# A transformer block with three mixers: a new order at three seams (the start, the way into the feed-forward, the last store)

## What was changed

It does three things. At the start, the token tile that was loaded behind the tenth block of `w_ada` is loaded one block later; tiles 4 to 7 are loaded one by one and squared between ScalarE's other work; a square root on two numbers is put ahead of the first squares; and the first turned tiles stand one block later on TensorE. At the seam, VectorE multiplies the last tile's accumulator by the gate row before its root is known, and the root goes into the residual sum; the low parts of first-step weights 6, 4 and 5 move to GpSimd, which waits for the last residual sum before the first of them; the sums and parts of the last two tiles are taken together, on VectorE and ScalarE. At the end, the last tile is finished and stored in two halves.

```diff
@@ -275,16 +277,17 @@
                                      (sub_g[:], io["sub_g"])):
                         sp.dma_start(dst, src).then_inc(small_in, 16)
                     sp.dma_start(spare[:, 0:4 * HD], io["da_lambda"].to_broadcast([P, 4 * HD])).then_inc(small_in, 16)
-                if i in (7, 8, 9, 10):
-                    t = i - 7
+                if i in TOKENS_BEHIND:
+                    t = TOKENS_BEHIND.index(i)
                     sp.dma_start(xt[0][:, t, :], xv[:, t, :]).then_inc(x0_in[t], 16)
             for j in range(4):
                 sp.wait_ge(x0_in[j], 16)
                 sp.dma_start(v_raw[:, 2 * j:2 * j + 2, :], io["w_v"][:, 2 * j:2 * j + 2, :]).then_inc(wv_in[j], 16)
-            sp.wait_ge(ada_used, ADA)
-            sp.dma_start(xt[1][:], xv[:, 4:8, :]).then_inc(x_in[1], 16)
+            for j in range(4):
+                sp.wait_ge(ada_used, ADA - 3 + j)
+                sp.dma_start(xt[1][:, j, :], xv[:, 4 + j, :]).then_inc(x1_in[j], 16)
             sp.wait_ge(turned, 8)
-            sp.dma_start(xt[2][:, 0:2, :], cv).then_inc(x_in[2], 16)
+            sp.dma_start(xt[2][:, 0:2, :], cv).then_inc(ctx_in, 16)
 
             def store_v(t):
                 sp.wait_ge(v_copied, 2 * t + 2)
@@ -395,7 +398,7 @@
                     mm = pe.transpose(row_bank(k)[:, 2 * P + 2 * j:2 * P + 2 * j + 2], rows[:, k % 2, j * P:(j + 1) * P], ident[0:2, 0:2])
                 mm.then_inc(row_turned, 1)
 
-            BETWEEN = {13: 0, 14: 1, 15: 2}
+            BETWEEN = {14: 0, 15: 1}
             pe.wait_ge(silu_ready, 1)
             for k in range(KC):
                 if k >= 4:
@@ -412,8 +415,9 @@
                     pe.wait_ge(small_in, 80)
                 if k:
                     turn_rows(k - 1)
+            transposes(2)
+            turn_rows(KC - 1)
             transposes(3)
-            turn_rows(KC - 1)
 
             def value(t, k):
                 tok = slice(t * P, (t + 1) * P)
...
@@ -494,16 +498,16 @@
 
         @block.scalar
         def _(act):
-            def statistics(c):
+            def square(t):
+                c = t // 4
+                j = t - CH[c][0]
+                act.wait_ge(*((x0_in[j], 16), (x1_in[j], 16), (ctx_in, 16))[c])
+                if t:
+                    act.wait_ge(sq_done, t)
+                act.activation(junk, xt[c][:, j, :], ACT.Square, accum_out=ss[:, t:t + 1]).then_inc(sq_done, 1)
+
+            def root(c):
                 a, b = CH[c][0], CH[c][-1] + 1
-                if c:
-                    act.wait_ge(x_in[c], 16)
-                for t in CH[c]:
-                    if c == 0:
-                        act.wait_ge(x0_in[t], 16)
-                    if t:
-                        act.wait_ge(sq_done, t)
-                    act.activation(junk, xt[c][:, t - a, :], ACT.Square, accum_out=ss[:, t:t + 1]).then_inc(sq_done, 1)
                 act.wait_ge(mean_ready, c + 1)
                 act.activation(rs[:, a:b], ss[:, a:b], ACT.Sqrt).then_inc(rs_ready, 1)
 
@@ -555,21 +559,32 @@
             act.activation(econd[:], cond[:], ACT.Exp, scale=-1.0).then_inc(e_ready, 1)
             act.wait_ge(lam_dots, 1)
             act.activation(lamd[:, 2:4], lamd[:, 0:2], ACT.Exp).then_inc(lam_exp, 1)
+            act.wait_ge(lam_exp, 1)
+            act.activation(rs[:, 0:2], lamd[:, 2:4], ACT.Sqrt).then_inc(table_ready, 1)
+            act.wait_ge(table_ready, 1)
             def v_weight_hi(k):
                 act.wait_ge(wv_in[k // 2], 32)
                 act.activation(v_hi[:, k, :], v_raw[:, k, :], ACT.Copy).then_inc(vh_ready[0], 1)
 
-            statistics(0)
+            for t in CH[0]:
+                square(t)
+            root(0)
             modulate(0)
             modulate(1)
             for u in range(2, 6):
                 v_weight_hi(2 * (u - 2))
                 modulate(u)
+                if u >= 4:
+                    square(u)
             modulate(6)
+            square(6)
+            square(7)
             modulate(7)
-            statistics(1)
+            root(1)
             values(0)
-            statistics(2)
+            for t in CH[2]:
+                square(t)
+            root(2)
             values(1)
             modulate(8)
             modulate(9)
@@ -797,10 +812,13 @@
                 v.tensor_scalar(A[:, k, :], ps[:, 2:4], scale_b[:, k:k + 1], norm_g[:, 0, k:k + 1], ALU.add, ALU.mult)\
                  .then_inc(ab_ready, 1)
 
-            def statistics(c):
+            def mean(c):
                 a, b = CH[c][0], CH[c][-1] + 1
                 v.wait_ge(sq_done, b)
                 v.tensor_scalar(ss[:, a:b], ss[:, a:b], 1.0 / D, EPS, ALU.mult, ALU.add).then_inc(mean_ready, 1)
+
+            def normalise(c):
+                a, b = CH[c][0], CH[c][-1] + 1
                 v.wait_ge(rs_ready, c + 1)
                 ch.link(v.reciprocal(rs[:, a:b], rs[:, a:b]))
                 for t in CH[c]:
@@ -848,7 +866,8 @@
             for k in range(4):
                 copy_rows(k + 1)
                 modulation(k)
-            statistics(0)
+            mean(0)
+            normalise(0)
             copy_rows(5)
             modulation(4)
...
@@ -864,9 +883,11 @@
             for k in range(3, KC):
                 unit(k)
                 v_weight_lo(k - 1)
+            mean(1)
             v_weight_lo(7)
-            statistics(1)
-            statistics(2)
+            normalise(1)
+            mean(2)
+            normalise(2)
             for u in range(8, 16):
                 unit(u)
...
         ORDER0 = (0, 3, 1, 2, 4, 6, 5)
...
@@ -2288,24 +2313,25 @@
             pe.wait_ge(fw_lo_ready, PRODUCTS + 1)
             pe.wait_ge(full_ready, KC * LAST)
             mm = product(0, 1)
-            pe.wait_ge(w0_lo, w0_at(1))
-            pe.wait_ge(part_lo, 2 * FH - 1)
+            pe.wait_ge(*w0_lo_of[1])
+            pe.wait_ge(part_lo, 5)
             pe.wait_ge(taken, TL)
             product(1, 0).then_inc(prod0, 1)
-            pe.wait_ge(w0_lo, w0_at(2))
-            pe.wait_ge(part_lo, 2 * FH)
+            pe.wait_ge(*w0_lo_of[2])
+            pe.wait_ge(part_lo, 6)
             product(2, 0).then_inc(prod0, 1)
-            pe.wait_ge(w0_lo, w0_at(4))
+            pe.wait_ge(*w0_lo_of[4])
             pe.wait_ge(t_lo_ready[T2], 1)
             product(4, 0, lambda k: pe.wait_ge(t2b_lo_ready, k // 2 + 1)).then_inc(prod0, 1)
-            pe.wait_ge(w0_lo, w0_at(6))
+            pe.wait_ge(*w0_lo_of[6])
             pe.wait_ge(z_ready, 1)
             product(6, 0, lambda k: pe.wait_ge(t_lo_ready[T4], k + 1)).then_inc(prod0, 1)
-            pe.wait_ge(w0_lo, w0_at(5))
+            pe.wait_ge(*w0_lo_of[5])
             product(5, 0, lambda k: pe.wait_ge(t_lo_ready[B22], k + 1)).then_inc(prod0, 1)
             pe.wait_ge(prod0, PRODUCTS)
...
@@ -2332,12 +2358,13 @@
                     act.wait_ge(acc_done, t - 1)
                 act.activation(m_hi[t % 2][:], m[:, :, t * P:(t + 1) * P], ACT.Copy).then_inc(m_hi_ready, 1)
 
-            def square(t):
+            def square(t, between=lambda: None):
                 act.wait_ge(acc_done, t + 1)
                 if t:
                     act.wait_ge(ss_ready, 2 * t)
                 act.activation(junk[:], psum[:, 2 * (t % 2) * HALF:2 * (t % 2 + 1) * HALF], ACT.Square,
                                accum_out=ss[:, t % 2, 0:1]).then_inc(ss_ready, 1)
+                between()
                 act.wait_ge(mean_ready, 2 * t + 1)
                 act.activation(rs[:, t % 2, 0:1], ss[:, t % 2, 0:1], ACT.Sqrt).then_inc(root_ready, 1)
 
@@ -2420,10 +2447,8 @@
             first_weight_hi(6)
             first_weight_hi(1)
             first_weight_hi(2)
-            square(LAST)
-            first_weight_hi(4)
-            first_weight_hi(5)
-            modulate(LAST - 1, 0, 5)
+            square(LAST, lambda: modulate(LAST - 1, 0, 2))
+            modulate(LAST - 1, 2, 5)
             act.wait_ge(prod0, prod0_at(0))
             act.wait_ge(taken, TL)
             act.activation(t1, banks[0], ACT.Copy).then_inc(t1_ready, 1)
@@ -2431,10 +2456,14 @@
             act.sem_inc(fw_hi_ready, PRODUCTS)
             weight_hi(1, 1, 0)
             modulate(LAST - 1, 5, KC)
-            t1_hi(LAST - 1)
+            modulate(LAST, 0, KC // 2)
+            act.wait_ge(last_sums, 1)
+            act.activation(t1_part[0][:, :, two_first], h2[:, 0:KH, two_first], ACT.Copy).then_inc(part_hi, 1)
+            act.wait_ge(last_sums, 2)
+            act.activation(t3_part[0][:, :, two_first], h2[:, 0:KH, two_second], ACT.Copy).then_inc(part_hi, 1)
+            first_weight_hi(4)
             act.wait_ge(t2_sum, 2)
             t_part_hi(T2, slice(0, KH), slice(0, HALF // 2))
-            t3_hi(LAST - 1)
 
...
@@ -2484,11 +2513,9 @@
                 weight_hi(p + 1, q + 1, 6)
 
             every, far = slice(0, KH), slice(HALF // 2, HALF)
-            modulate(LAST, 0, KC // 2)
-            t1_hi(LAST)
-            t3_hi(LAST)
```

(108 more changed lines are left out.)

## What the kernel has to compute

```python
def modulate(x, g, shift, scale):
    return rms_norm(x, g) * (1 + scale) + shift

def reference(...):
    mod_x = jnp.split((jax.nn.silu(c) @ w_ada[l] + b_ada[l])[:, None, :], 6, axis=-1)
    ...
    h = modulate(x, norm_g[l, 0], mod_x[0], mod_x[1])
    qa, ka, va, u, qw, kw, vw, gate = split_mixer_inputs(h @ w_in[l])
    ...
    ya = diff_attention(qa, ..., lam, da_subln_g[l], lam_init)
    yb = multiscale_pool(u, pool_w[l], pool_scale[l])
    yc = window_sink_attention(qw, kw, vw, kwc, vwc, wa_sink[l])
    mix = merge_branches(ya, yb, yc, gate, w_branch[l], w_out[l])
    x = x + mod_x[2] * rms_norm(mix, norm_g[l, 1])
    h2 = modulate(x, norm_g[l, 2], mod_x[3], mod_x[4])
    x = x + mod_x[5] * rms_norm(swiglu(h2, w_ffn_in[l], w_ffn_out[l]), norm_g[l, 3])
```

## Where the time went without the edit

| What | Before |
|---|---|
| median of 3 runs | 1778.73 us (1776.87 to 1779.0) |
| the profiled execution: its own time | 1778.41 us |
| the profiled execution: span in the trace | 1776.4 us |
| TensorE matmul busy | 1737.5 us (98%) |
| VectorE / ScalarE / GpSimd busy | 1222.7 (69%) / 804.2 (45%) / 766.7 us (43%) |
| 0 to 42 us: TensorE busy | 35.59 us |
| 42 to 75 us: TensorE busy | 31.53 of 33 us |
| 1125 to 1160 us (the seam): TensorE busy, granted clock | 30.23 of 35 us, 0.95 |

### One profiled run, no edit

The page is one execution under the profiler, slowest core; times in us unless marked ns, Lnnn a source line. Parts: engine busy times, 40 slices in busy tenths (PEclk is TensorE's granted clock), DMA queues, the critical chain, the costliest instruction groups (busy, mean ns, idle before and its releaser), DMA issues. The chain is left out here.

```text
span 1776.4 us, 25757 instructions
## 1 busy us (share of the span) xinstructions
PE 1737.5 (98%) x9180; PEld 1479.4 (83%) x9180; DVE 1222.7 (69%) x1719; ACT 804.2 (45%) x1576; POOL 766.7 (43%) x494
## 2 busy tenths in 40 slices
PE   8999999999998999999999999899999999999998
PEld 6997888888887999899988878778888888888886
DVE  3528688879958999778843366875666566576766
ACT  3525333434637888656520145633333333344453
POOL 1407677776633899420022242465555555400000
PEclk9999999999999999999999999999999999999999
DMA  8333333445767665512034242233223323386734
GB/s 329 106 103 123 115 119 143 156 153 182 265 172 210 170 146 137 151 33 72 1 143 160 89 166 84 83 106 120 94 94 127 121 94 128 114 278 208 253 102 177
DMA packets 98375, 249.86 MB, mean 141 GB/s; under 512 B 12257, under 2 KB 25953, under 8 KB 98146
## 3 DMA queue, kind: packets, MB, share of 16 engines
q1 hardware_dynamic: 98274, 248.52, 41.9%
HBM read 183.07 MB, written 65.41 MB: 140 GB/s over the span
## 5 line engine op out<-in xcount | busy, mean ns | idle before, releaser
L736 POOL TENSOR_TENSOR ring<-raw_w,ring 128x512 fp32r<-128x512 f32 x120 | 186.9, 1575 | 139.9 <-ACT ring L607 139.8
L78 PE MATMUL psum<-h_hi,ring 128*128 128x512 f32 x400 | 156.8, 392 | 3.0 <-ACT z L653 2.0
L80 PE MATMUL psum<-h_hi,ring 128*128 128x512 f32 x400 | 156.4, 391 | 0.0
L79 PE MATMUL psum<-h_lo,ring 128*128 128x512 f32 x400 | 156.2, 391 | 0.0
L78 PE MATMUL psum<-u_slot 128*128 128x512 f32 x308 | 120.5, 391 | 0.9 <-DVE u_slot L2933 0.7
L80 PE MATMUL psum<-u_slot 128*128 128x512 f32 x308 | 120.2, 390 | 0.0
L79 PE MATMUL psum<-u_slot 128*128 128x512 f32 x308 | 119.9, 389 | 0.0
L607 ACT ACTIVATE ring<-raw_w 128x512 fp32r<-128x512 f32 x120 | 72.5, 625 | 101.0 <-DVE raw_w L895 32.3
L1386 DVE TENSOR_REDUCE mx<-psum 128x1 f32<-128x1280 f32 x64 | 95.1, 1486 | 6.8 <-PE psum L1272 6.0
L1319 ACT ACTIVATE e<-psum,neg_m 128x1280 f32<-128x1280 f32 x64 | 85.0, 1328 | 31.2 <-DVE neg_m L1387 31.2
L2532 POOL TENSOR_TENSOR cut_lo<-i_raw,cut_hi 128x512 fp32r<-128x512 f32 x44 | 66.8, 1520 | 59.2 <-ACT cut_hi L2387 59.2
(11 more groups left out here) (412 smaller groups left out, 5219.0 us busy)
## 6 DMA issues: line engine op xcount, KB each, us to landing
raw_w<-in_w_pairs SPq DMA_DIRECT2D x40, 512.0 KB, 4.6
qk_dram<-room SPq DMA_DIRECT2D x26, 512.0 KB, 3.6
room<-in_w_ada SPq DMA_DIRECT2D x24, 512.0 KB, 5.4
gates_dram<-ost SPq DMA_DIRECT2D x24, 512.0 KB, 3.0
b_g<-gates_dram SPq DMA_DIRECT2D x8, 1536.0 KB, 7.5
stage<-in_w_ff SPq DMA_DIRECT2D x22, 512.0 KB, 5.9
i_raw<-in_w_ff SPq DMA_DIRECT2D x22, 512.0 KB, 4.8
f_dram<-h SPq DMA_DIRECT2D x22, 512.0 KB, 3.3
```

What stands on the lines that cost most here:

```text
L78: pe.matmul(out, sh, mh, start=first, stop=False, skip_group_check=onto)
L79: pe.matmul(out, sh, ml, start=False, stop=False, skip_group_check=onto)
L80: return pe.matmul(out, sl, mh, start=False, stop=last, skip_group_check=onto)
L736: pool.tensor_tensor(w_lo[i], source(p, i), w_hi[i].bitcast(F32), ALU.subtract).then_inc(w_lo_ready, 1)
```

## A guess before measuring

TensorE, busy in 98% of the span, was taken as the bound, so only idle stretches could be won: 1.0 + 1.7 + 0.5 = 3.2 us, from 1778.7 to about 1775.5 us, with 1772.3 to 1778.2 for 8 times in 10.

## Timing with the edit

Run time stayed within half a per cent, up by 0.30%.

The change made the kernel slower: 1783.06 us (median of 11 runs) against 1779.0 us (median of 11), a ratio of 1.0030 with a 95% interval of 1.0022 to 1.0037.

What follows compares the result with a forecast made beforehand.

Steps and rivals of the forecast that it cites:

- 1.0 us won at the seam: Way into the feed-forward: TensorE's waits of 2.0 and 1.6 us go in part, VectorE limits the gain to 1.0 us.
- 1.7 at the start: Kernel start: 0.9 us of weight waits and most of 1.2 us for normalised tokens can go; 1.7 us counted.
- 0.5 at the end: Kernel end: last operation of 1.28 us halved, half the tile sent 0.6 us sooner, last transfer half as long; 0.5 us.
- The path: At the seam: TensorE, once ahead, runs into VectorE, busy without a break from 1143.38 us until the second step's weights at 1151.14.
- The length of VectorE's list: At the seam: keeps the last sums and parts, gains one weight sum, starts only 0.4 to 1.5 us earlier.
- the way to the other side: GpSimd's cuts stretch VectorE's operations and extra squares delay the start's modulations: near 1780 us; slower by over 0.2%: chance 0.04.
- The copy of the first product: At the seam: TensorE waits 2.0 us for it; reading the accumulator before its root brings it about 1.5 us earlier.
- The next step's first product: At the seam: about 3 us earlier, as GpSimd no longer has tile 6's half sums ahead of that weight.
- All named waits: At the start: of 5.8 us for weights, 0.9 can go (4.9 stays), and most of 1.2 us for normalised tokens.

## Looking back

### Why the prediction was wrong

It forecast 1775.5 us, by three terms: 1.0 us won at the seam, 1.7 at the start, 0.5 at the end. In the traces the seam cost 3.2 us, the start cost 0.2 to 2.3, and the end gave 0.4. The measured 1783.06 us lies outside the range of 1772.3 to 1778.2, on the other side of the 1779.0 us before.

**The main cause: GpSimd holds VectorE off at the seam.** From the first feed-forward product to the output stage the kernel took 433.7 us before and 436.9 after, and with the seam's part of the change alone also 436.9 (ratio 1.0025). The change moved GpSimd's low parts of the sixth tile 5.3 us earlier, gave it three weight cuts, and so laid six of its operations over VectorE's sums and subtractions. Five of these then took 1.7 to 2.3 us instead of 0.7 to 1.2, and a group of five low parts 4.7 instead of 3.6. That is 6.5 us of overlap where the kernel before had 3.7. Alone, the three weight cuts take VectorE 0.7 us each, 2.0 in all; beside VectorE on GpSimd they cost it 1.1 us each, 3.3 in all. VectorE came 3.3 us later to the weights of the second feed-forward step, and in the traces of all nine kernels that were run the output stage began 407.1 or 407.2 us behind that moment, whether TensorE's clock had fallen at the seam or not. With nearly all these GpSimd cuts left out, made narrow or moved, and VectorE's list unchanged, the stretch fell to 432.4 us and the ratio to 1.0003.

**The step that failed at the seam.** The path was right: TensorE's gains run into VectorE, which must first reach the second step's weights. The length of VectorE's list was wrong. The prediction said that VectorE's list "is hardly shorter" and "starts only 0.4 to 1.5 us earlier", so that 1.0 us remained. It priced the list by durations before, as if GpSimd's new places changed none of them. It named the mechanism (GpSimd's cuts beside VectorE's operations "stretch" them, about 1780 us) as the way to the other side, but gave it 0.04. The trace of before already had such stretched operations (1.78 us for a cut that takes 0.69), so 1.1 us for each new overlap could have been put into the sum. Two cuts narrowed to 8 of 128 columns gave back 1.7 us of the 3.2 in the trace. In the Trainium skill, "SBUF — State Buffer", section "SBUF: two separate sides" says that VectorE and GpSimd share one pair of ports, held for a whole instruction by the one that starts first, and that a VectorE operation with two SBUF inputs contends with a GpSimd operation that reads SBUF. The trace agrees: a weight sum narrowed to 32 elements, a size that takes 0.18 us alone, took 1.26 us and ended 0.05 us behind GpSimd's cut.

**The copy of the first product.** It was to come 1.5 us earlier; TensorE's wait for it only fell from 2.0 to 1.8 us. VectorE did read the accumulator before its root was known. But the two weight sums ahead of it took 1.79 and 1.68 us under GpSimd's earlier low parts, ScalarE's cuts waited for them, and the last square began 1.3 us behind the first product's start instead of 0.6 us ahead of it. With GpSimd made to wait for these two sums, the square began 1.9 us sooner and TensorE's wait was 0.7 us. The next step's first product came 2.1 us earlier against the first one, where 3 was forecast; the gain was lost again before the products of token parts.

**The start.** All named waits went (0.9 us for weights, 1.2 for normalised tokens), but 1.7 us were not won. Turned one block later, the tiles reach VectorE later, and VectorE, in its own order, copies the last modulation row only behind them: a new wait of 2.6 us, which the prediction didn't look for. The value products began at 42.4 us instead of 40.9. In five of the six traces with the new places TensorE ran part of the value products at the lower clock (0.91 granted over 20 us), and the first key product came at 122.1 to 123.1 us instead of 120.8; in three traces with the old places the clock stayed up. With the tiles back at their old places the wait was 0.2 us and the key product came at 120.1 us. The changes at the start and the end alone took 1.0007 of the time before, with an interval (0.9997 to 1.0017) that holds 1, so the start's loss is shown by traces only.

**The end.** Right: 0.4 us from the last matmul to the end of the span, for a forecast of 0.5.

The stretches add up: 3.2 us at the seam, 0.2 (profiled) to 1.6 us (the start and the end alone) at the start, less 0.4, is 3.0 to 4.4 us; the medians differ by 4.1. The two profiled executions themselves differ by 1.7 us, since the stretch between the first key product and the seam, where the kernels are alike, was 1.3 us shorter in the change's trace: the lower clock seen around 160 us before is absent there. How the part of the seam's 3.2 us beyond the two narrowed cuts is shared among the other collisions was not separated: an added GpSimd wait took two of them away and set another in their place.

### What to carry to other kernels

Work given to an idle GpSimd isn't free while VectorE runs a chain of two-input subtractions that TensorE waits for: look at what VectorE does in the same microseconds, add the whole stretch (here 1.1 us each), and place such cuts where VectorE reads PSUM or waits. A cut that takes VectorE 0.7 us can cost it more from GpSimd (here 1.1) than on its own list. A wait that delays GpSimd can simply move the collision to the next operation, so check the whole chain. When a transpose or another small producer is moved on one engine, follow the in-order lists of the engines behind it to the next thing that TensorE needs.

### What the runs showed of the hardware

A VectorE subtraction that begins beside a running GpSimd cut isn't slowed in proportion to its size: it ends at most about its own length after GpSimd's operation does. A weight sum of 512 elements ended 0.54 us after it (1134.12 and 1133.58 us, in the change), and one narrowed to 32 elements 0.05 us after it, so that it took 1.26 us instead of 0.18. GpSimd pays as well where VectorE began first: a VectorE cut that began 0.22 us ahead of GpSimd's took its usual 0.68 us and GpSimd's took 1.62 instead of 1.30, and the two low parts of the sixth tile took 3.47 us in the change and 2.73 us where GpSimd was made to wait and VectorE ran no two-input operation from SBUF beside them. VectorE's modulation from PSUM kept its 1.36 us, with a GpSimd cut over most of it before and none after. With a weight cut moved wholly beside it, it took 1.37 us and the cut 1.30.

TensorE's granted clock, which has the two levels 2.4 and 1.2 GHz, fell at or after gaps at the seam and the start. Behind 2.6 us of waiting, the first product of token parts ran eight matmuls 0.43 us apart instead of 0.23. Of the seven traces with this wait (2.5 to 2.6 us) at this place, the clock fell behind it in four and not in three. Such falls also stand where no kernel differs (around 160 us in eight of the nine traces, around 540 us in all), and single runs of one kernel spread over 5 to 9 us, so that a stretch of 1 us is read from the trace and hardly from the time.
